# Two-layer encoder: token-block sums of the feed-forward moved ahead of the third and fourth weight splits

## What was changed

On VectorE the first three token sums and their `_lo` parts move ahead of the gating of the first pair; the sums and two of the `_lo` parts stand ahead of the split of chunk 2. The two remaining sum operations stand behind the split of chunk 3, and the gating of chunk 3's first tile moves behind the weight sums of chunk 5. On ScalarE the three `mix_hi` copies are spread between the gate activations and the split of chunk 2, and the second gate of the second pair stands between the two pieces of chunk 4's split. The first piece (`sum_hi`) no longer waits for chunk 2 to be used; the second does. On TensorE the first fast chunk waits for the gate activations ahead of its first two products and for `h_made` only behind them.

```diff
-                def piece_hi(ch, n, j):
+                def piece_hi(ch, n, j, first=False):
                     if j == 0:
                         act.wait_ge(sums_made, n + 1)
-                        act.wait_ge(chunk_used, ch.c - 1)
-                    else:
+                    if j == 0 or first:
+                        act.wait_ge(chunk_used, ch.c - 1 - (first and j == 0))
+                    if j:
                         act.wait_ge(raw_landed[ch.s], 16 * ch.nth + 16)
                         act.wait_ge(fourth_made, n + 1)
...
                 copy_blocks(layer)
+                mix_split(0)
                 plain_gate(0, 0)
+                mix_split(1)
                 make_hi(act, Chunk(c_ffn + 2))
+                mix_split(2)
                 plain_gate(0, 1)
-                for j in range(3):
-                    mix_split(j)
                 make_hi(act, Chunk(c_ffn + 3))
                 plain_gate(1, 0)
-                for j in range(PIECES):
-                    piece_hi(Chunk(c_ffn + 4), fast_nth(layer, PLAIN, 0), j)
+                piece_hi(Chunk(c_ffn + 4), fast_nth(layer, PLAIN, 0), 0, first=True)
                 plain_gate(1, 1)
+                piece_hi(Chunk(c_ffn + 4), fast_nth(layer, PLAIN, 0), 1, first=True)
                 fast_pair(PLAIN, first=True)
...
-                make_lo(dve, Chunk(c_ffn + 2))
                 dve.wait_ge(block_copied, 4 * layer + 4)
                 mine(nc.vector.tensor_tensor(x_t1, x_b12, f32(xT_hi[:, 0:4, tok0]), ALU.subtract))
                 nc.vector.tensor_tensor(x_t1, x_t1, f32(xT_lo[:, 0:4, tok0]), ALU.subtract).then_inc(mix_made, 1)
-                plain_up(0, 0)
-                plain_up(0, 1)
-                dve.wait_ge(mix_made, 4 * layer + 1)
                 nc.vector.tensor_tensor(x_b12, x_b22, x_b12, ALU.subtract).then_inc(mix_made, 1)
                 dve.wait_ge(mix_made, 4 * layer + 2)
                 nc.vector.tensor_tensor(x_b22, x_b22, x_t1, ALU.subtract).then_inc(mix_made, 1)
+                mix_lo_part(0)
+                mix_lo_part(1)
+                make_lo(dve, Chunk(c_ffn + 2))
+                mix_lo_part(2)
+                plain_up(0, 0)
+                plain_up(0, 1)
                 make_lo(dve, Chunk(c_ffn + 3))
-                for j in range(3):
-                    mix_lo_part(j)
                 mine(nc.vector.tensor_tensor(x_b22, f32(xT_hi[:, 4:8, tok0]), x_b22, ALU.subtract))
                 nc.vector.tensor_tensor(x_b22, x_b22, f32(xT_lo[:, 4:8, tok0]), ALU.add).then_inc(mix_made, 1)
                 weight_sums(Chunk(c_ffn + 4), fast_nth(layer, PLAIN, 0))
-                plain_up(1, 0)
                 for j in range(PIECES):
                     piece_lo(Chunk(c_ffn + 4), fast_nth(layer, PLAIN, 0), j)
                 weight_sums(Chunk(c_ffn + 5), fast_nth(layer, PLAIN, 1))
+                plain_up(1, 0)
                 plain_up(1, 1)
...
                     elif first:
-                        pe.wait_ge(h_made, NH * layer + 2 * PLAIN)
+                        pe.wait_ge(gate_made, NH * layer + 2 * PLAIN)
                         pe.wait_ge(mix_lo_made, 4 * layer + 3)
...
                     fast_product(ps[:, b1, 0:256], s2, t2).then_inc(product_made, 1)
+                    if first and not up:
+                        pe.wait_ge(h_made, NH * layer + 2 * PLAIN)
```

## What the kernel has to compute

```python
def swiglu(x, w_gate, w_up, w_down):
    return (jax.nn.silu(x @ w_gate) * (x @ w_up)) @ w_down

for layer in range(DEPTH):
    ...
    x = layer_norm(DEEPNORM_ALPHA * x + m, *mix_norms[layer])
    x = layer_norm(DEEPNORM_ALPHA * x + swiglu(x, *ffn_params[layer]), *ffn_norms[layer])
```

## Where the time went without the edit

| | before |
|---|---|
| median of 3 runs | 1398.75 us (1397.09 to 1399.62) |
| profiled execution | 1397.88 us, span 1396.0 us |
| TensorE (PE) busy | 1363.1 us (98%) |
| VectorE (DVE) busy | 890.4 us (64%) |
| ScalarE (ACT) busy | 520.2 us (37%) |
| GpSimd (POOL) busy | 163.5 us (12%) |
| PE's share of the chain that ended last | 88% |

### One profiled run, no edit

One profiled execution on the slowest core, in us unless ns is written; L12 is line 12 of the kernel. 1 busy time (PEld: TensorE's weight loads), 2 busy tenths in 40 slices (PEclk: granted clock), 3 DMA queues, 4 the chain that ended last, 5 costly groups with the idle time before them and its releaser, 6 DMA issues.

```text
span 1396.0 us, 19531 instructions
## 1 busy us (share of the span) xinstructions
PE 1363.1 (98%) x7873; PEld 1197.7 (86%) x7873; DVE 890.4 (64%) x1133; ACT 520.2 (37%) x649; POOL 163.5 (12%) x151
## 2 busy tenths in 40 slices
PE   7998999989999999999999999999998999999997
PEld 7876888989999988898888888888887999998886
DVE  4689966688889623466455554554267888984326
ACT  3438844434444322144242323333144334433222
POOL 4001012111111000060202020000040111110000
PEclk9999999999999999999999999999999999999999
DMA  6210012233232422222221212132222323233221
GB/s 218 78 44 31 31 31 62 90 94 117 90 120 90 151 91 91 91 84 84 91 90 60 90 60 90 61 113 69 93 89 78 105 90 120 90 122 120 92 90 60
DMA packets 84024, 124.28 MB, mean 89 GB/s; under 512 B 2688, under 2 KB 61312, under 8 KB 83968
## 3 DMA queue, kind: packets, MB, share of 16 engines
q1 hardware_dynamic: 83968, 123.49, 27.1%
HBM read 121.39 MB, written 2.10 MB: 88 GB/s over the span
## 4 chain that ended last, share of the span: by engine, by line
PE 88%; DVE 7%; ACT 2%; issue 1%; POOL 1%; DMA 0%; DVEq 0%; POOLq 0%; SPq 0%; ACTq 0%
PE ps L1459 22%; PE ps L1461 22%; PE ps L1460 22%; PE ps L1534 20%; DVE w_lo L402 1%; ACT w_hi L398 1%; POOL w_lo L402 1%; PE ps L1472 1%; PE ps L1677 1%; DVE acc L996 1%; PE ps L1861 1%; DVE mix_lo L1264 0%; DMA x_tok<-in_x 0%; DVE x_tok L1179 0%; DVE x_tok L1211 0%
## 5 line engine op out<-in xcount | busy, mean ns | idle before, releaser
L402 DVE TENSOR_TENSOR w_lo<-raw,w_hi 128x2048 fp32r<-128x2048 f32 x67 | 153.5, 2292 | 306.5 <-ACT w_hi L398 306.5
L1459 PE MATMUL ps<-xT_hi,w_hi 128*128 128x256 f32 (+1 forms) x992 | 306.7, 309 | 9.1 <-issue 8.5
L1460 PE MATMUL ps<-xT_lo,w_hi 128*128 128x256 f32 (+1 forms) x992 | 305.5, 308 | 0.0
L1461 PE MATMUL ps<-xT_hi,w_lo 128*128 128x256 f32 (+1 forms) x992 | 305.5, 308 | 0.0
L398 ACT ACTIVATE w_hi<-raw 128x2048 fp32r<-128x2048 f32 x73 | 139.6, 1913 | 313.7 <-PE ps L1534 157.4
L1459 PEld LDWEIGHTS ps<-xT_hi,w_hi 128*128 128x128 f32 x992 | 190.4, 192 | 19.1 <-issue 9.3
L1461 PEld LDWEIGHTS ps<-xT_hi,w_lo 128*128 128x128 f32 x992 | 190.5, 192 | 8.8
L1460 PEld LDWEIGHTS ps<-xT_lo,w_hi 128*128 128x128 f32 x992 | 190.3, 192 | 8.7
L824 ACT ACTIVATE sum_hi<-w_sum 128x1536 fp32r<-128x1536 f32 x36 | 53.7, 1491 | 200.3 <-PE ps L1461 176.2
L1460 PE MATMUL ps<-mix_lo,sum_hi 128*128 128x256 f32 x432 | 122.8, 284 | 0.0
L1459 PE MATMUL ps<-mix_hi,sum_hi 128*128 128x256 f32 x432 | 122.7, 284 | 0.0
(11 more groups left out here) (200 smaller groups left out, 2412.4 us busy)
## 6 DMA issues: line engine op xcount, KB each, us to landing
raw<-in_l_w_in SPq DMA_DIRECT2D x31, 1024.0 KB, 5.1
raw<-in_l_ffn_w_gate SPq DMA_DIRECT2D x22, 1024.0 KB, 5.3
raw<-in_l_ffn_w_up SPq DMA_DIRECT2D x22, 1024.0 KB, 5.3
raw<-in_l_ffn_w_down SPq DMA_DIRECT2D x22, 1024.0 KB, 5.0
raw<-in_l_w_out SPq DMA_DIRECT2D x12, 1024.0 KB, 5.1
x_tok<-in_x SPq DMA_DIRECT2D x4, 512.0 KB, 7.3
out<-x_tok SPq DMA_DIRECT2D x8, 256.0 KB, 2.1
ln_gb<-in_l_ln_mix_g SPq DMA_DIRECT2D x2, 512.0 KB, 5.2
```

The source lines that it names most:

```text
L402: eng.tensor_tensor(w_lo[ch.s][:], raw[ch.s][:], f32(w_hi[ch.s][:]), ALU.subtract)\
L1459: nc.tensor.matmul(dst, a[0], b[0], start=start, stop=False)
L1460: nc.tensor.matmul(dst, a[0], b[1], start=False, stop=False)
L1461: return nc.tensor.matmul(dst, a[1], b[0], start=False, stop=stop)
```

## Measured

Faster: a run takes 0.91% less time than it did.

The kernel after took 1385.63 us (median of 6 runs, 1384.91 to 1386.5), the kernel before 1398.36 us in the same series (1397.09 to 1399.84). The ratio is 0.9909 (95% interval 0.9899 to 0.9918): 12.7 us, or 0.9%, were saved.

The account below looks back on a forecast made before the run. TensorE was taken to bound the kernel, stopping once per layer ahead of the first fast chunk. Removing stop and low clock, 2 x (4.28 + 1.45) = 11.5 us, gave 1387.3 us, range 1385.0 to 1392.0.

Parts of the forecast that it names:

- The stop goes entirely: TensorE, ahead of each layer's first fast chunk: the stop, 4.28 us in layer 0, was to vanish in both layers.
- The token sums fit into VectorE's idle time: VectorE's idle 9.15 us ahead of chunk 2's split: four sums and two splits, 7.3 us, ending near 264.2, before 264.75.
- The first fast chunk's weight split is ready about 6 us early: VectorE's split of chunk 4: done near 284, six microseconds before TensorE asks for it at 290.2.
- Nothing is given back in the fast pairs: Fast pairs behind the first fast chunk: TensorE stays their bound, so little of the saving should be given back.
- The low clock costs 1.45 us in each layer: First 60 matmuls after the stop: 8.65 us where full pace needs 7.2; this loss was to go in both layers.
- The strongest way to slower: VectorE's six moved operations run 2.8 times as long, stopping TensorE some 11 us before chunk 2: about 1413 us; slower: 0.02.

## Looking back

### Why the prediction was right, and which term was too small

The cause of the measured outcome: before, TensorE, the engine that bounds this kernel, stopped for 4.28 us (4.27 in layer 1) between the last classical tile and the first fast chunk, and then ran at half clock for 3.2 us in layer 0 and 5.0 us in layer 1. After, the fast chunk follows at the usual distance of 0.23 us and at full clock. Putting a stop of 2.56 us back at that place, with no work added, gave back 8.3 us of the 12.7.

- *The stop goes entirely.* Right: no idle time is left there in either layer of the kernel after. It was said that the stop was ended by the last hidden tile, with the weight split of the first fast chunk late behind it. Both were shown: with only TensorE's wait for the tiles moved behind its first two fast products, a stop of 1.51 us was left, ended by the weight split, and the kernel took 1389.63 us; with only the order on VectorE and ScalarE changed, a stop of 0.83 us was left, ending 0.1 us after the last tile, and it took 1387.62 us.
- *The token sums fit into VectorE's idle time.* Right. They and two splits ended at 264.98 us, 0.84 us before the next weight split could start. The forecast was near 264.2; its own terms (six operations of 1.22 us from 256.72) make 264.0, and 265.1 in this execution, which came to the stretch 1.04 us later than that of the kernel before.
- *The first fast chunk's weight split is ready about 6 us early.* Right: it ended at 285.21 us, and TensorE came to it at 291.16. The estimate was 284, or 285.0 with the lateness of 1.04 us.
- *Nothing is given back in the fast pairs.* Right: stops and low clock removed add up to 12.5 us, and the medians differ by 12.7. In the profiled executions the lead of the kernel after was 4.83 us at the 61st fast matmul of layer 0 and still 4.84 us at the last classical matmul of layer 1, so the fast pairs between gave nothing back.
- *The low clock costs 1.45 us in each layer.* This term was too small. The prediction measured it in layer 0 and took layer 1 to be the same, by a stretch that shows only that the clock was low. In layer 1 of the kernel before, 60 matmuls took 9.42 us instead of 7.2: 2.22 us. With it, and with each stop counted from start to start (4.43 us, not 4.28), the sum of 11.5 us becomes 12.5. The predicted 1387.3 us was 1.7 us too high: some 1.1 us by these two sizes, and 0.4 us because it started from 1398.75 us, where before took 1398.36 us beside after. The measured 1385.63 us lies near the lower end of the range of 1385.0 to 1392.0 us, which left little room for a larger gain.
- *The strongest way to slower*, token sums slowed down nearly threefold on VectorE, did not come: each took 1.22 or 1.23 us, as before.

Left open: the new order has several parts (the token sums, the first piece of the split that no longer waits, the later gating of one tile), and they weren't run one by one. Which of them the order's gain needs is not shown.

### What to carry to other kernels

Look for the places where the bounding engine stops between two phases, and list everything that it waits for there, each with its own end: taking away the last wait alone shortens the stop only to the next one, so the order of the helpers and the placement of the wait were both needed here. Place a wait ahead of the first instruction that truly needs it: a wait for work that can't begin before the bounding engine's own last instruction is a stop by construction (0.83 us here, with the helpers already in their new order). Price a stop with the clock behind it, and measure that at every place, not at one.

### What the hardware showed

After a stop of 4.28 us the matmuls of 256 columns came every 0.213 us instead of 0.12 us, until 297.7 us (3.2 us long) in layer 0 and until 1086.2 us (5.0 us) in layer 1: the same stop, a different length at the lower of the two levels (1.2 and 2.4 GHz). After stops of 0.83 and 1.51 us, in both layers, the granted clock stayed at 1.00. After 2.56 us it stayed at 1.00 in layer 0 and fell to 0.50 in layer 1 of one and the same execution. The executions without a trace fit this: with stops of 4.28 us the mean granted clock of the whole kernel was 0.994 in each of nine, with 0.83 or 1.51 us it was 0.998 or 0.999 in each of ten, and with 2.56 us it was 0.998 in three and 0.995 and 0.996 in two. So the loss behind a stop isn't fixed by the stop's length.

The Trainium skill (TensorE: Matmul & The Clock Gate, section "Wait — 56ns, not 53.3ns?") puts the distance of back-to-back matmuls at the columns divided by 1.2 GHz at the low level, which makes an estimate of 213 ns for 256 columns; the traces agree, with 0.213 us. For the full level it has the columns divided by 2.4 GHz and some 2.5 ns more, which makes an estimate of 109 ns from that page; these traces show 0.12 us, and here the measurement decides.
